# Large weight units loaded as two column halves in place of four sets of rows

## The edit

From w_out on, a large unit comes by two transfers in place of four. Each carries one half of the unit's columns over all 128 partitions (2 MB, or 1.5 MB in the third pass). TensorE waits for a half just ahead of the matmuls that read it. The bound of 8 MB under way and the bounds of the last five transfers are the same, and so are the transfers of the mix stage.

```diff
-QUARTERS = 4
+HALVES = 2
...
-        part_loaded = [sem(f"part_loaded{i}") for i in range(SLOTS)]
-        second_loaded = [sem(f"second_loaded{i}") for i in range(SLOTS)]
+        loaded = [sem(f"loaded{i}") for i in range(SLOTS)]
...
-            for q in range(QUARTERS if wide else 1):
-                slot = (turn + q // 2) % SLOTS
-                laps, signals = (second_lap, second_loaded) if q % 2 else (lap, part_loaded)
-                laps[slot] += 1
-                parts.append((signals[slot], 16 * laps[slot]))
-                transfers.append((n, slice(q, P, QUARTERS) if wide else slice(0, P), *parts[-1]))
+            for q in range(HALVES if wide else 1):
+                slot = (turn + q) % SLOTS
+                lap[slot] += 1
+                parts.append((loaded[slot], 16 * lap[slot]))
+                width = size // HALVES if wide else size
+                transfers.append((n, slice(q * width, (q + 1) * width), *parts[-1]))
...
-            n, rows, _, _ = transfers[t]
-            return len(range(P)[rows]) * stream[n][1]
+            cols = transfers[t][1]
+            return P * (cols.stop - cols.start)
...
-                sp.dma_start(ring[rows, at:at + size], src[rows, :]).then_inc(signal, 16)
+                sp.dma_start(ring[:, at + cols.start:at + cols.stop], src[:, cols]).then_inc(signal, 16)
...
-                if q == 0:
-                    for signal, landed in parts:
-                        pe.wait_ge(signal, landed)
+                signal, landed = parts[q]
+                pe.wait_ge(signal, landed)
```

More of the change, by code:

```diff
@@ L262, in build @@
         stream += [(w_end[half], D // 2) for half in range(2)]
-        unit_slots, transfers, lap, second_lap = [], [], [0] * SLOTS, [0] * SLOTS
+        unit_slots, transfers, lap = [], [], [0] * SLOTS
         turn = 0
@@ L332, in _ @@
             sp.dma_start(dt_cols[:, :, :], w_dt).then_inc(dtw_loaded, 16)
-            for t, (n, rows, signal, landed) in enumerate(transfers):
-                src, size = stream[n]
+            for t, (n, cols, signal, landed) in enumerate(transfers):
+                src, _ = stream[n]
                 at = unit_slots[n][0] % SLOTS * STEP
```

## The computation

```python
h    = rmsnorm(x, norm_mix_pre)
proj = h @ w_in                       # 2048 x 5136: conformer GLU, z, x/B/C, dt
u    = silu(layernorm(causal_depthwise_conv(c_a * sigmoid(c_g), conv_dw_w)))
y    = gated_rmsnorm(ssd_chunked(silu(conv4(xbc)), dt) + D * x, z)
x    = x + rmsnorm(concat([u, y]) @ w_out, norm_mix_post)      # w_out 2048 x 2048
h    = rmsnorm(x, norm_ffn_pre)
f    = (silu(h @ w_gate) * (h @ w_up)) @ w_down                # 2048 x 5632, 5632 x 2048
x    = x + rmsnorm(f, norm_ffn_post)
```

## Where the time went without the edit

| | |
|---|---|
| Time, median of 3 runs (lowest, highest) | 599.94 us (599.7, 601.84) |
| Span of the profiled execution (slowest core) | 598.7 us |
| Spans of the 8 cores | 595.4 to 598.7 us |
| TensorE matmul busy | 365.4 us (61%) |
| VectorE, ScalarE, GpSimd busy | 65.4, 53.6, 6.0 us |
| DMA | 200.25 MB, mean 334 GB/s |
| DMA in the chain that ended last | 98% |
| Mean granted TensorE clock, by core | 0.778 to 0.803 |

### Profiler output for the unedited kernel

One profiled execution on the slowest core, in us unless ns is written; L12 is line 12 of the kernel. 1 busy time (PEld: TensorE's weight loads), 2 busy tenths in 40 slices (PEclk: granted clock), 3 DMA queues, 4 the chain that ended last, 5 costly groups with the idle time before them and its releaser, 6 DMA issues.

```text
span 598.7 us, 5935 instructions; the slowest of 8 cores (595.4 to 598.7 us)
## 1 busy us (share of the span) xinstructions
PE 365.4 (61%) x2577; PEld 182.9 (31%) x2577; DVE 65.4 (11%) x124; ACT 53.6 (9%) x108; POOL 6.0 (1%) x26
## 2 busy tenths in 40 slices
PE   3999999999955444643355434556546433554346
PEld 3758558587521111110111001111111212232123
DVE  2241011477300100000000000000000000000001
ACT  3242011221410100000000000000000100000000
POOL 3000000000000000000000000000000000000000
PEclk9999999999986767677767876776676687667767
DMA  8999999999999999999999999999999999999975
GB/s 268 332 342 342 339 340 338 346 349 342 343 345 342 345 342 342 350 343 339 348 332 352 342 340 342 339 343 348 345 339 351 347 338 344 345 337 341 347 272 160
DMA packets 11649, 200.25 MB, mean 334 GB/s; under 512 B 2916, under 2 KB 3172, under 8 KB 3560
## 3 DMA queue, kind: packets, MB, share of 16 engines
q1 hardware_dynamic: 11472, 199.63, 97.6%
q10 hardware_dynamic: 152, 0.24, 0.1%
HBM read 199.60 MB, written 0.26 MB: 334 GB/s over the span
## 4 chain that ended last, share of the span: by engine, by line
DMA 98%; SPq 0%; issue 0%; PE 0%; DVE 0%; ACT 0%; DVEq 0%
DMA ring<-in_w_ffn 44%; DMA ring<-in_w_down 20%; DMA ring<-in_w_glu 13%; DMA ring<-in_w_out 8%; DMA ring<-in_w_z 3%; DMA ring<-in_w_c 3%; DMA ring<-in_w_blocks 3%; DMA ring<-in_w_last 2%; DMA ring<-in_w_end 1%; SPq L341 0%; SPq L331 0%; DVE h_row L767 0%; PE ps L959 0%; ACT sq_work L507 0%; SPq L332 0%
## 5 line engine op out<-in xcount | busy, mean ns | idle before, releaser
L1028 PE MATMUL ps<-ring,h_t 128*32 128x512 f32 (+1 forms) x768 | 129.6, 842 | 133.0 <-DMA ring<-in_w_ffn 133.0
L1028 PEld LDWEIGHTS ps<-ring,h_t 128*32 128x32 f32 x768 | 35.0, 156 | 225.1 <-issue 225.1
L959 PE MATMUL ps<-ring,hid_t 128*32 128x256 f32 x704 | 62.0, 525 | 67.8 <-DMA ring<-in_w_down 66.9
L849 PE MATMUL ps<-x_t,ring 128*128 128x256 f32 x384 | 84.6, 380 | 0.0
L849 PEld LDWEIGHTS ps<-x_t,ring 128*128 128x128 f32 x384 | 72.6, 190 | 12.6 <-issue 2.9
L959 PEld LDWEIGHTS ps<-ring,hid_t 128*32 128x32 f32 x704 | 31.5, 149 | 98.1 <-issue 91.4
L756 DVE TENSOR_TENSOR hidden<-ps,silu_gate 128x512 f32<-128x512 f32 (+1 forms) x3 | 1.9, 647 | 262.0 <-PE ps L1028 262.0
L827 PE MATMUL ps<-ring,x_t 128*64 128x512 f32 x128 | 28.3, 595 | 0.0
L535 ACT ACTIVATE silu_gate<-ps 128x512 f32<-128x512 f32 (+1 forms) x3 | 1.7, 562 | 238.0 <-PE ps L1028 238.0
L959 PE MATMUL ps<-ring,y_t 128*32 128x512 f32 x64 | 12.2, 929 | 11.7 <-DMA ring<-in_w_out 11.7
L639 DVE SCALAR_TENSOR_TENSOR xs_t<-x_pad,par,xs_t 128x256 f32<-128x256 f32 x24 | 11.6, 484 | 45.8 <-ACT x_pad L438 45.2
(11 more groups left out here) (157 smaller groups left out, 139.5 us busy)
## 6 DMA issues: line engine op xcount, KB each, us to landing
ring<-in_w_ffn SPq DMA_DIRECT2D x64, 1024.0 KB, 24.5
ring<-in_w_down SPq DMA_DIRECT2D x40, 1024.0 KB, 24.5
ring<-in_w_ffn SPq DMA_DIRECT2D x32, 768.0 KB, 22.9
ring<-in_w_glu SPq DMA_DIRECT2D x8, 2048.0 KB, 19.3
ring<-in_w_out SPq DMA_DIRECT2D x16, 1024.0 KB, 24.1
ring<-in_w_blocks SPq DMA_DIRECT2D x6, 2048.0 KB, 18.7
ring<-in_w_z SPq DMA_DIRECT2D x4, 2048.0 KB, 19.0
ring<-in_w_c SPq DMA_DIRECT2D x2, 2048.0 KB, 18.3
```

Source lines behind the costliest of these rows:

```text
L849: last = pe.matmul(ps[:, block_bank(m), 0:WIN], w[:, b, k, :], x_t[:, k, :], start=(k == 0), stop=(k == KC - 1))
L959: last = pe.matmul(tile(bank, j)[:, 0:width], chunk, w[:, i, j, b, :], start=(first and i == 0), stop=(final and i == len(chunks) - 1))
L1028: last = pe.matmul(tile(pass_banks(i)[g], j)[:, 0:width], h_t[:, k, :], w[:, g, j, :], start=(k == 0), stop=(k == KC - 1))
```

## Expected

The prediction took the weight transfers to bound the kernel before the change and where it acts. From 599.9 us it added 1 for the transfer's form and took off 0.3 for the removed wait: about 600.6 us, range 596 to 609.

## Timing with the edit

The kernel now needs 0.51% more time.

The kernel became slower by half a per cent: 604.0 us against 600.5 us for the kernel before in the same comparison (medians), ratio 1.0051, 95% interval 1.0038 to 1.0065. One disturbed run of the changed kernel is left out of the ratio; by it the loss is 3.1 us of 600.5, with 2.3 to 3.9 us in the interval. The profile of the kernel after is that of core 4, the slowest, with a span of 602.8 us; the cores lie between 597.1 and 602.8 us.

What follows compares the result with a forecast made beforehand.

Steps and rivals of the forecast that it cites:

- The kernel is bound by its transfers: Before the change and where it acts: weight transfers bind, DMA share 0.99 and 1.00 at 342 and 344 GB/s.
- The earlier start of TensorE: At large units, TensorE may start on a first half some 6 us sooner, off the path; worth 0 to 0.5 us.
- The end stays the same: Kernel end: last eight matmuls start only when the second w_end has landed, at 593.33 us; they and the norm unchanged.
- The form of the transfer: Wide units: rows of 16 KB over 128 partitions, as in the mix stage; 1 us put on it.
- The small sum: Wide units: the 1 us put on the form, with readings from no change to at worst 4% of 436 us.
- The strongest way to slower: Wide units: 2 MB form lands at the mix stage's rate; near 608 us at half the gap; slower by over 0.5%: 0.33.
- The chances: Whole kernel: faster by over 0.5% 0.15, within 0.5% 0.52, slower by over 0.5% 0.33.
- the room above: Whole kernel: range up to 609 us over the predicted 600.6; mix stage's rate at half the gap gives near 608 us.

Runs made afterwards that it cites:

- row halves: Against the kernel before: two 2 MB transfers for each large unit, each of every second partition (64 rows of 32 KB), TensorE waits for both; 606.0 us, ratio 0.9999.

## Afterwards

### Why the prediction was right in its range and too small in its size

The main cause first. The change made the kernel 3.1 us slower (604.0 against 600.5 us, ratio 1.0051) since in the third pass of w_gate and w_up, whose units are 3 MB, a column half is read from HBM as 128 rows of 12 KB with 12 KB left out after each. There the rate fell from 344 to 331 GB/s (means of the eight cores, 390 to 450 us), 2.8 us for the pass's 25.17 MB. With the change undone in that pass alone the ratio was 0.9999; with the change kept and each half of that pass packed in HBM it was 1.0003.

- *The kernel is bound by its transfers.* This held. The DMA share stayed at 0.99 or more from 30 to 560 us, and the time followed the rate.
- *The earlier start of TensorE is worth 0 to 0.5 us.* This held as far as the runs can tell. After the change its 46 waits in the three passes were at most 4.7 us long, in place of 24 of at most 7.9 us, and the idle time in them fell from 133.0 to 119.1 us, but it was off the path. With the column halves kept and TensorE waiting for the whole unit again the kernel took 608.73 against 605.95 us, a ratio of 1.0040 (1.0026 to 1.0054), whose interval overlaps that of the change itself: no gain of the earlier start shows.
- *The end stays the same, as the last eight matmuls start only when w_end has landed.* This missed by a few tenths of a microsecond. It held on four of the eight cores, the slowest among them. In the slowest, w_last and w_end took 17.7 us before and after, and the last eight matmuls took 1.12 us in place of 0.68, at a granted clock of 0.50 in place of 1.00. On the other four cores TensorE was behind: w_last had landed and its 32 last matmuls, 3.6 to 3.7 us, ended last. With the column halves kept and TensorE waiting for the whole unit, all eight cores ended as before; with two sets of whole rows and the same wait, six did. What makes the longer end is thus not shown; it is there too in the kernels whose ratios are 0.9999 and 1.0003, so it is not the loss.
- *The form of the transfer, column halves of 2 MB over all partitions, costs 1 us.* This term was mis-sized: the whole change measured 3.1 us, 2.8 of them by the rate of the third pass. The prediction took the form to be rows of 16 KB, like those of the first projection, and priced all large units alike. It passed over two things that the code shows: the third pass has units of 3 MB, with halves of 12 KB a row, and a half's rows are cut out of longer rows, whereas the units of the first projection are each read whole. For the 4 MB units the price was about nothing: 342 to 344 GB/s from 160 to 380 us, as before, and a ratio of 0.9999 with them in column halves. The small sum was right for them and missed the pass that loses.
- *The strongest way to slower: the 2 MB form lands at the 332 GB/s of the first projection.* This was not what happened. After the change a step of w_out in the chain was 24.47 us for 8.39 MB, 343 GB/s, with rows of 16 KB over all partitions. The low rate by landings is thus not that of the form. It was the reading of a single step: steps of that stage in the kernel before took 18.49 to 19.86 us for the same 6.29 MB, 340 to 317 GB/s, and the step read as 332 GB/s took 18.51 us after the change, 340 GB/s. The time went to the slower side by another way, found in one pass.
- *The chances.* Within 0.5% was given the most, 0.52; the measured 0.51% lies just beyond that bound, where 0.33 had been put. The time of 604.0 us lies within the range of 596 to 609. That is in part luck, as the room above was priced from this rival and not from the pass that loses.

Two rivals were told apart. The size of a transfer is not the cause: with two transfers of 2 MB by sets of whole rows the ratio was 0.9999, and with column halves in transfers of 1 MB it was 1.0029 (1.0015 to 1.0043). An equal price for each added row gave nearly the right total with every large unit in four column quarters (rows of 8 and 6 KB): 614.65 us, where 9.4 us of loss had been expected and 8.5 were measured. It still was wrong: it asks for 1.004 with the 4 MB units alone in halves, where 0.9999 was measured, and the same number of rows, with those of the third pass packed, ran at 1.0003 (0.9982 to 1.0024).

The Trainium skill says in "DMA: Bandwidth & Descriptors", section "Latency and other measured facts", that row pitches in HBM of 512 KiB and more at large powers of two are slow, and advises to pad the pitch by a few KiB or to lay tiles out contiguously. The remedy agrees with the run in which the halves were packed (340.6 against 331.4 GB/s); the pitch here is 24 KB, and the power of two among the two pitches, 32 KB with rows of 16 KB, showed no loss. The page's section "Bandwidth" has the rule to batch transfers to at least 1 MiB; here 1 MB and 2 MB of whole rows ran alike (ratio 0.9999), and so did the transfers of 0.75 MB of the third pass in the kernel before, at 344 GB/s with up to 8 MB under way.

What stays open: why 12 KB of every 24 loses 3 to 4% of the rate, 6 KB of every 24 about 5%, 8 KB of every 32 under 1%, and 16 KB of every 32 nothing. Halves of 16 and 8 KB in the 3 MB unit, which would part the length from the pitch, were not tried.

### What to carry to other kernels

When a stream is bound by DMA, a column slice of a packed array is another read pattern than the whole array, and its price can differ from one unit size to the next: work out row length and pitch for every size in the stream, and look at the rate stage by stage, since a loss of 4% in one pass was only 0.5% of the kernel's time. Where a half is wanted early, pack each half by itself in HBM. A theory that gives the right total for a larger dose has to give the right stage too.

### What the runs showed of the hardware

- Rates of one core with all eight reading, by row read and distance of the rows in HBM: whole rows of 24 KB 341.8 to 344.3 GB/s, 12 KB packed 340.6, 12 KB of every 24 KB 331.4 to 333.4, 6 KB of every 24 KB 325.8 (means of the eight cores, 390 to 450 us). The kernels ran on different chips, whose other stretches differ by 2 to 3 GB/s.
- The granted clock of TensorE followed the form of its waits. With one wait for each large unit the cores had means of 0.765 to 0.805 (the kernel before, TensorE waiting for the whole unit again, row halves); with waits by halves 0.722 to 0.768 (all the others). It is clear from 160 to 380 us, with means of the eight cores of 0.71 to 0.73 against 0.64 to 0.65. From 390 to 450 us it is less so (0.70 to 0.72 against 0.67 to 0.71), and the kernel that waits for the whole unit in this pass alone had 0.68 there. The matmuls were the same, in more and shorter bursts with shorter idle times between them, and the clock stood for more of the span at 1.2 GHz in place of 2.4. TensorE was busy 388.2 against 365.4 us.
- The time hardly depended on that clock: with the change kept except in the third pass it was 0.730 to 0.766 and the ratio 0.9999 (0.9988 to 1.0011). Only at the very end does it show, where the last eight matmuls took 1.12 us at 1.2 GHz and 0.68 us at 2.4.
